# A decoder layer on eight cores: the sample unit in five parts, and projections with 30 places per supertile

**Profile.** One profiled execution on the slowest core, in us unless ns is written; L12 is line 12 of the kernel. 1 busy time (PEld: TensorE's weight loads), 2 busy tenths in 40 slices (PEclk: granted clock), 3 DMA queues, 4 the chain that ended last, 5 costly groups with the idle time before them and its releaser, 6 DMA issues.

```text
span 3544.3 us, 74189 instructions; the slowest of 8 cores (3500.9 to 3544.3 us)
## 1 busy us (share of the span) xinstructions
PE 2973.7 (84%) x24824; PEld 1735.1 (49%) x24824; DVE 1968.8 (56%) x3482; ACT 1361.2 (38%) x2042; POOL 509.1 (14%) x452
## 2 busy tenths in 40 slices
PE   0788878778768778888888888997999999999997
PEld 0455555555545455554555555544444444444444
DVE  0456654556657556656666666543456456455444
ACT  0444444444424444543455444422233233233221
POOL 2011111111112111110111010112201301211300
PEclk9899988899979889999999999998999999999998
DMA  9388776687696695757645343436443343343343
GB/s 164 82 157 142 137 144 127 128 156 142 107 217 118 113 159 87 133 101 146 120 76 109 61 103 73 99 136 147 127 155 110 134 156 115 116 167 101 123 173 118
DMA packets 165048, 450.16 MB, mean 127 GB/s; under 512 B 25651, under 2 KB 77107, under 8 KB 147387
## 3 DMA queue, kind: packets, MB, share of 16 engines
q0 software_dynamic: 74112, 195.45, 33.9%
q1 hardware_dynamic: 90575, 249.97, 23.2%
HBM read 577.82 MB, written 74.51 MB: 184 GB/s over the span
## 4 chain that ended last, share of the span: by engine, by line
PE 58%; DMA 12%; DVE 11%; issue 11%; ACT 6%; another core or an unknown queue 1%; DVEq 1%; POOL 0%; ACTq 0%; SPq 0%; POOLq 0%
PE ps_pair L475 27%; PE ps_pair L826 9%; DMA sb_Xb<-pool,sb_ptT 8%; PE ps_pair L683 6%; PE ps_pair L571 2%; PE ps_pair L717 2%; PE ps_pair L595 2%; DVE sb_smx L1438 2%; PE ps_one L742 2%; DMA sb_w_fs<-w_d 1%; PE ps_one L611 1%; PE ps_one L731 1%; PE ps_pair L721 1%; ACT sb_PTb L1026 1%; DVE sb_TG L1423 1%
## 5 line engine op out<-in xcount | busy, mean ns | idle before, releaser
L475 PE MATMUL ps_pair<-sb_h2Tb,sb_w_fs 128*128 128x512 bf16 (+1 forms) x3040 | 633.3, 370 | 30.2 <-DMA sb_w_fs<-w_d 17.5
L1707 POOL DMA_INDIRECT sb_Xb<-pool,sb_ptT x256 | 245.3, 958 | 1839.4 <-PE ps_pair L571 490.5
L475 PEld LDWEIGHTS ps_pair<-sb_h2Tb,sb_w_fs 128*128 128x128 bf16 x3040 | 289.3, 99 | 371.4 <-issue 50.6
L683 PE MATMUL ps_pair<-sb_ident,sb_Xb 128*128 128x128 bf16 x4096 | 299.9, 239 | 150.5 <-DMA sb_Xb<-pool,sb_ptT 94.9
L1339 DVE TENSOR_REDUCE sb_mx<-ps_pair 128x1 f32<-128x512 f32 (+2 forms) x576 | 331.3, 617 | 88.6 <-PE ps_pair L571 44.1
L1054 ACT ACTIVATE sb_Ps<-ps_pair,sb_sm_n 128x1024 bf16<-128x1024 f32 (+1 forms) x136 | 145.5, 1070 | 563.4 <-DVE sb_sm_n L1440 404.5
L683 PEld LDWEIGHTS ps_pair<-sb_ident,sb_Xb 128*128 128x128 bf16 x4096 | 275.9, 108 | 170.6 <-issue 166.3
L1066 ACT COPY sb_XT<-ps_pair 128x1024 bf16<-128x1024 bf16 x256 | 250.4, 1015 | 229.5 <-PE ps_pair L683 189.7
L1026 ACT ACTIVATE sb_PTb<-ps_pair 128x1024 bf16<-128x1024 f32 x320 | 286.0, 899 | 131.9 <-PE ps_pair L595 73.2
L1179 DVE TENSOR_TENSOR sb_aT<-sb_SIL,ps_pair 128x512 bf16<-128x512 f32 (+1 forms) x198 | 126.9, 643 | 361.5 <-ACT sb_SIL L1146 358.1
L826 PE MATMUL ps_pair<-sb_w_f,sb_aT 128*128 128x512 bf16 x1452 | 318.4, 379 | 4.3 <-DVE sb_aT L1179 4.3
(11 more groups left out here) (214 smaller groups left out, 4232.8 us busy)
## 6 DMA issues: line engine op xcount, KB each, us to landing
sb_w_fs<-w_d SPq DMA_DIRECT2D x95, 1024.0 KB, 6.1
sb_xr<-xpT SPq DMA_DIRECT2D x64, 256.0 KB
sb_R<-xp SPq DMA_DIRECT2D x32, 512.0 KB, 4.6
yp<-sb_R SPq DMA_DIRECT2D x32, 512.0 KB, 6.1
w_d<-w_ff POOLq DMA_DIRECT2D x22, 512.0 KB
hT_d<-sb_hT SPq DMA_DIRECT2D x8, 1024.0 KB, 13.8
sb_wq<-w_ada POOLq DMA_DIRECT2D x32, 256.0 KB
sb_hT<-hT_d SPq DMA_DIRECT2D x8, 1024.0 KB
```

Of the source, the lines that this page charges most:

```text
L475: m = h.matmul(o, lhs(kc), rhs(kc), start=kc == 0, stop=kc == KC - 1)
L683: m = h.transpose(o[:, j * 128:(j + 1) * 128], X[:, j * KVL + kc * 128:j * KVL + (kc + 1) * 128], ident[:])
L1707: h.indirect_dma_start(out=Xb[m % NXB][:, :], out_offset=None, in_=pool_d[g][:, :], in_offset=bass.IndirectOffsetOnAxis(ap=ptT[0:NPG, 2 * ...
```

**Old kernel.**

| what | us |
|---|---|
| time, median of 3 runs | 3731.75 |
| the runs | 3549.88, 3842.11, 3731.75 |
| span of the profiled execution (slowest core) | 3544.3 |
| spans of its 8 cores | 3500.9 to 3544.3 |
| TensorE busy | 2973.7 (84%) |
| VectorE busy | 1968.8 (56%) |
| ScalarE busy | 1361.2 (38%) |
| GpSimd busy | 509.1 (14%) |

**Computes.**

```python
# per layer, for the prompt group and for the sample group, with the same weights
ada = ada_terms(c, w_ada, b_ada)                       # shift, scale, gates
h = x * (1 + ada[1]) + ada[0]
z = h @ w_in                                           # 1024 -> 4256
q_lat, kv_lat, kr, conv_in, gates = split(z)
q = (rms_norm(q_lat, q_norm_g) @ w_uq)                 # 8 heads of 64 + 32 (rotary)
c_kv = rms_norm(kv_lat, kv_norm_g); k_rope = apply_rope(kr)
b_g, c_g, v_c = split(conv_in); u = c_g * v_c
cy = short_conv(u, conv_w)                             # 3 taps: sum over k of u[t + k] * conv_w[k]
# prompt: causal attention over 2048 positions, keys and values from c_kv @ w_ukv
# sample: 16384 past positions in 128 pages per row, from a paged latent cache
def step(carry, pid):                                  # online softmax, page by page
    m, l, acc = carry
    c = cache_kv_latent[layer, pid]; kr = cache_k_rope[layer, pid]
    s = scores(c, kr)                                  # q_abs . c + q_r . kr, scaled
    m_new = maximum(m, max(s)); corr = exp(m - m_new); p = exp(s - m_new)
    acc = acc * corr + p @ c
    return (m_new, l * corr + sum(p), acc)
mix = (sigmoid(g_a) * (o @ w_oa) + sigmoid(g_c) * ((b_g * cy) @ w_oc)) @ w_o
x = layer_norm(ALPHA * x + g1 * mix)
h2 = x * (1 + sc2) + sh2
f = (silu(h2 @ w_ff1) * (h2 @ w_ff3)) @ w_ff2
x = layer_norm(ALPHA * x + g2 * f)
# also returned: c_kv, k_rope and the last two conv inputs
```

**Change tried.** A unit of the sample attention is cut into five parts instead of three: page transposes of the next unit's first tile; weights; values; page transposes of the second tile with the rotary columns; scores of the next unit, and at a pair's end the turned result. Values thus come before the next unit's scores. The projections yield at 30 places per supertile instead of 19, with 300 parts over 240 places; in attention 380 parts lie over the same 336 places. The convolution taps of VectorE, two channels and six instructions at a time before, are put singly or in twos between other work. One wait is added ahead of the fill of Vst on GpSimd.

```diff
@@ -329,11 +329,11 @@
...
     def second_half(nt):
         if nt == TS:
-            return (("uq", 0), ("uq", 1), ("cv", 3), ("qb", 0), ("uq", 2), ("qb", 1), ("uq", 3), ("b", 0), ("b", 1), ("qb", 2), ("qb", 3), ("b", 2), ("b", 3))
+            return (("uq", 0), ("uq", 1), ("cv", 3), ("qb", 0), ("uq", 2), ("qb", 1), ("uq", 3), ("b", 0), ("qb", 2), ("b", 1), ("qb", 3), ("b", 2), ("b", 3))
         return (("uq", 0), ("cv", 3), ("b", 0), ("b", 1), ("qb", 0), ("b", 2), ("b", 3))
 
     def yields_at(nt):
-        return (2, 3, 5, 7, 8, 9, 11, 12) if nt == TS else ()
+        return (1, 2, 3, 5, 7, 8, 10, 12) if nt == TS else ()
 
@@ -377,18 +377,18 @@
...
 
 
-    N_THIRD = 3 * NUNIT
-    H_PROJ = 3 * (NUNIT * 60 // 136)
-    Y_PROJ = 19 * NS
+    N_PART = 5 * NUNIT
+    H_PROJ = 5 * (NUNIT * 60 // 136)
+    Y_PROJ = 30 * NS
     Y_PRE = 16
     Y_ATT = Y_PRE + len(blks)
 
-    def weave(steps, third, h0, h1, n_yield):
+    def weave(steps, part, h0, h1, n_yield):
         y, k = 0, h0
...
             y += 1
             while k < h0 + (h1 - h0) * y // n_yield:
-                third(k)
+                part(k)
                 k += 1
@@ -470,6 +470,10 @@
...
             m.then_inc(ps_full, 1)
 
+        def count_again(*k):
+            n_full[0] += 1
+            filled_at[k] = n_full[0]
+
         def mm(o, lhs, rhs, KC):
@@ -487,23 +491,30 @@
...
                     m = h.matmul(o[:, 0:QL], hTp[:, kc, ts_], w_in1[:, kc, 0:QL], start=kc == 0, stop=kc == 7)
                 filled(m)
+                yield
                 o = open1("zk", p, t)
...
             def conv(j):
                 o = open2("cv", p, j)
+                n_full[0] -= 1
                 for c in range(2):
+                    if c:
+                        yield
                     c0 = CONV0 + CD * (c + 1) + j * 128
                     m = mm(o[:, c * 512:c * 512 + n], lambda kc: w_in1[:, kc, c0:c0 + 128], lambda kc: hTp[:, kc, 0:n], 8)
+                count_again("cv", p, j)
                 filled(m)
 
             for t in range(nt):
-                latents(t)
+                yield from latents(t)
                 yield
             for j in range(3):
-                conv(j)
+                yield from conv(j)
                 yield
             for t in range(nt):
+                if p and t == 2:
+                    yield
                 h.wait_ge(nb_rdy, tile0(p) + t + 1)
@@ -521,8 +532,10 @@
...
                                 m = h.matmul(o[a * 64:(a + 1) * 64, c * 512:c * 512 + n], w_kv[:, kc, hh * 128:hh * 128 + QKN], nT[:, 3 + kc, 0:n], start=kc == 0, stop=kc == 1, skip_group_check=True)
                     filled(m)
-                yield
+                    yield
                 for t in range(nt):
+                    if t == 2:
+                        yield
                     o = open1("V", p, t)
@@ -544,7 +557,7 @@
...
                     filled(m)
                 elif what == "cv":
-                    conv(t)
+                    yield from conv(t)
                 elif what == "b":
@@ -667,21 +680,21 @@
...
                 filled(m)
 
-        def sample_pages(i):
+        def sample_pages(i, a):
             pr, k = unit(i)
...
                 return
             n = page_unit(i)
-            for a in range(2):
-                h.wait_ge(xb_ld[(2 * n + a) % NXB], 16 * ((2 * n + a) // NXB + 1))
-            for a in range(2):
-                X = Xb[(2 * n + a) % NXB]
-                for kc in range(2):
-                    open1("xt", i, a, kc)
-                    o = bank_bf("xt", i, a, kc)
-                    for j in range(TOK):
-                        m = h.transpose(o[:, j * 128:(j + 1) * 128], X[:, j * KVL + kc * 128:j * KVL + (kc + 1) * 128], ident[:])
-                    filled(m)
+            h.wait_ge(xb_ld[(2 * n + a) % NXB], 16 * ((2 * n + a) // NXB + 1))
+            X = Xb[(2 * n + a) % NXB]
+            for kc in range(2):
+                open1("xt", i, a, kc)
+                o = bank_bf("xt", i, a, kc)
+                for j in range(TOK):
+                    m = h.transpose(o[:, j * 128:(j + 1) * 128], X[:, j * KVL + kc * 128:j * KVL + (kc + 1) * 128], ident[:])
+                filled(m)
+            if a == 0:
+                return
             open1("xr", i)
@@ -741,6 +754,9 @@
...
                     m = h.matmul(o[a * 64:(a + 1) * 64, 0:KVL], PTs[:, j, a * 64:(a + 1) * 64], x, start=j == 0, stop=j == n - 1, skip_group_check=True)
             filled(m)
+
+        def sample_turned(i):
+            pr, k = unit(i)
             if k == NU:
@@ -847,23 +863,24 @@
...
         sample_queries()
 
-        def third(k):
-            i = k // 3
-            if k % 3 == 1:
+        def part(k):
+            i, more = k // 5, k // 5 + 1 < NUNIT
+            if k % 5 == 1:
                 sample_weights(i)
-            elif k % 3 == 0:
-                if i + 1 < NUNIT:
-                    sample_pages(i + 1)
-            else:
-                if i + 1 < NUNIT:
+            elif k % 5 == 2:
+                sample_values(i)
+            elif k % 5 == 4:
+                if more:
                     sample_scores(i + 1)
-                sample_values(i)
+                sample_turned(i)
+            elif more:
+                sample_pages(i + 1, k % 5 // 3)
 
         sample_scores(0)
-        weave((y for p in range(1, NS + 1) for y in proj(p)), third, 0, H_PROJ, Y_PROJ)
+        weave((y for p in range(1, NS + 1) for y in proj(p)), part, 0, H_PROJ, Y_PROJ)
         h.wait_ge(*last_out[7])
         small.remove(7)
-        weave(attention(), third, H_PROJ, N_THIRD, Y_ATT)
+        weave(attention(), part, H_PROJ, N_PART, Y_ATT)
         small.append(7)
@@ -945,12 +963,15 @@
...
                 up(h.copy(out=cg[j % 2][:, 0:n], in_=dbl("cv", p, j)[:, 0:n]), cg_rdy)
 
+            yield
             gate(0)
-            yield
-            gate(1)
             yield
             h.wait_ge(rinv_rdy, p + 1)
             for t in range(nt):
+                if t == 2:
+                    yield
+                    gate(1)
+                    yield
                 if p > 1:
@@ -963,9 +984,13 @@
...
             after()
             up(h.copy(out=krb[:, 0:nt, :], in_=krt[:, 0:nt, :]), krb_rdy)
+            if nt < TS:
+                gate(1)
+            yield
             gate(2)
             yield
             if p:
+                yield
                 yield
@@ -1055,15 +1084,14 @@
...
             up(h.activation(out=sm_c[par][:, :], in_=sm_n[1 - par if k else par][:, :], func=AF.Exp, bias=sm_n[par][:, 0:1], scale=-1.0), s_corr)
 
-        def sample_pages(i):
+        def sample_pages(i, a):
             pr, k = unit(i)
...
                 return
             h.wait_ge(*full("s", i - 1))
-            for a in range(2):
-                h.wait_ge(*full("xt", i, a, 1))
-                after()
-                out(h.copy(out=XT[a][:, 1, :, :].rearrange("p t k -> p (t k)"), in_=bank_bf("xt", i, a, 1)), "xt", i, a, 1)
+            h.wait_ge(*full("xt", i, a, 1))
+            after()
+            out(h.copy(out=XT[a][:, 1, :, :].rearrange("p t k -> p (t k)"), in_=bank_bf("xt", i, a, 1)), "xt", i, a, 1)
 
@@ -1077,17 +1105,17 @@
...
             modulate(1, kc)
 
-        def third(k):
-            i = k // 3
+        def part(k):
+            i = k // 5
             if i + 1 < NUNIT:
-                if k % 3 == 0:
-                    sample_pages(i + 1)
-                elif k % 3 == 2:
+                if k % 5 in (0, 3):
+                    sample_pages(i + 1, k % 5 // 3)
+                elif k % 5 == 4:
                     sample_weights(i + 1)
 
         sample_weights(0)
-        weave((y for p in range(1, NS + 1) for y in proj(p)), third, 0, H_PROJ, Y_PROJ)
-        weave(attention(), third, H_PROJ, N_THIRD, Y_ATT)
+        weave((y for p in range(1, NS + 1) for y in proj(p)), part, 0, H_PROJ, Y_PROJ)
+        weave(attention(), part, H_PROJ, N_PART, Y_ATT)
 
@@ -1228,6 +1257,14 @@
...
                 up(copy(Us[:, :, :, 0:2], csi[:]))
 
+            def tap(j, k):
+                u, cv = U[:, j, k:k + n], cvt[j % 2][:, 0:n]
+                after(1)
+                if k:
+                    up(h.scalar_tensor_tensor(out=cv, in0=u, scalar=convw[:, j, k:k + 1], in1=cv, op0=ALU.mult, op1=ALU.add))
+                else:
+                    up(h.tensor_scalar(out=cv, in0=u, scalar1=convw[:, j, 0:1], scalar2=None, op0=ALU.mult))
+
             def conv_in(j):
@@ -1238,13 +1275,20 @@
...
 
             for j in range(3):
+                if p and j == 2:
+                    tap(0, 0)
+                yield
                 conv_in(j)
                 yield
             for t in range(nt):
+                if p and t == 2:
+                    yield
                 h.wait_ge(*full("nT", p, t))
...
                 out(copy(nTp[:, :, t * 128:(t + 1) * 128], bank_bf("nT", p, t)[:, 0:KR0].rearrange("p (j q) -> p j q", q=128)), "nT", p, t)
             if p:
```

(53 more changed lines are left out.)

**After the run.** Run time went up by 6.9%.

| | before | after |
|---|---|---|
| time, median of 4 runs each, us | 3654.97 | 3783.80 |
| all runs, us | 3549.88, 3842.11, 3731.75, 3578.20 | 3783.10, 3824.31, 3784.49, 3782.21 |
| span of the profiled execution, us | 3544.3 | 3781.6 |
| last projection matmul (from the tile `hT`), us | 968.5 | 1058.8 |
| last gate matmul of the merges (same tile), us | 2424.0 | 2666.3 |

The kernel became slower: 1.0689 times before, 95% interval 1.0645 to 1.0734. In some executions the cores of one die run longer at a lower granted clock; every ratio in this document leaves these out, the medians do not.

What follows compares the result with a forecast made beforehand. No engine is full where the change acts; waits between engines bound it. Gains of 60 (gathers), 30 (score banks), 20 (VectorE) and 15 (clock) less 35 make 90 us off 3550 us: predicted 3462 us, range 3395 to 3530.

Steps and rivals of the forecast that it cites:

- the terms against the change: Sample units: values one fifth after weights may find PTs late, scores two fifths after weights instead of two thirds; 35 us back.
- the score banks: Projections and attention: page transposes in halves ask for fewer banks at once, cutting waits for sb_Ps; 30 us, an estimate.
- the gathers' wait: Page transposes in projections and attention: earlier values release gathers sooner, saving 60 of 95 us.
- the finer places: Projections: a VectorE less late behind taps or long parts, XR and its like, 20 us; clock 0.92, 15 us.
- The way to slower that it named: Softmax chain no longer fits short fifths; 136 units lose 0.7 us net each, gathers held by traffic: 3645 us; chance 0.08.

**Why the prediction was wrong.**

It forecast 3462 us (3395 to 3530) and 3783.8 us came.

**The main cause of the loss is the order of the five parts.** In the new order TensorE reaches two products before other engines have made their operands, and a third wait opens behind the scores. With the order of the parts alone changed to page tile, weights, page tile, then scores and values together, all else of the change kept, the kernel took 3475.99 us, 0.978 times before, instead of 3783.8 us, 1.069 times. It splits in two:

- *Distances of one part.* The scores came one part behind the transposes of the second page tile, the values one part behind the transposes of the weights. Between them stood one piece of other work, too little for the copies of the turned pages (XT by ScalarE and VectorE, XR by VectorE) and of the turned weights (PTs by VectorE). VectorE came to XR 1.4 us and to PTs 2.3 us after the transposes, mostly busy with other work; ScalarE was idle but needed 1.01 us for its copy. TensorE lost 209.3 us to these three from 90 to 1000 us, at most 3.8 us at a time. With both distances at two parts the copies of VectorE were about as late, the waits were 24.6 us, and the ratio went from 1.0689 to 1.0121. With only the page tile moved, three parts ahead of the scores, it was 1.0246.
- *Values ahead of the scores.* Behind the scores, the values product (about 1.04 us) kept TensorE busy while maximum and exponential held the score banks. With values moved back behind the scores, in the order with the longer distances, the ratio went from 1.0121 to 0.978, and the waits for the exponential's result (Ps) from 1000 to 2330 us from 148.0 to 56.3 us. In every kernel with values ahead, 1547 to 1607 us lay between the last projection matmul and the last gate matmul; in the three with values behind (the kernel before among them), 1455 to 1460 us.

All kernels of the study, with TensorE's waits over the whole profiled execution in us (P0 and P1 are the page transposes of the two tiles of the next unit, W those of the weights, V values, S scores) and the granted clock of the profiled core from 90 us to the last projection matmul and from there to the last gate matmul:

| places; order | ratio | XR, XT, PTs | Ps | gathers | clock |
|---|---|---|---|---|---|
| 19; P0 P1, W, S V (before) | 1 | 72.7 | 110.9 | 94.9 | 0.90, 0.94 |
| 30; P0, W, V, P1, S (the change) | 1.0689 | 315.5 | 157.9 | 22.3 | 0.93, 0.91 |
| 19; P0, W, V, P1, S | 1.0827 | 280.9 | 194.5 | 18.7 | 0.88, 0.93 |
| 30; P0, P1, W, V, S | 1.0246 | 107.3 | 193.5 | 55.4 | 0.94, 0.90 |
| 30; P0, W, P1, V, S | 1.0121 | 69.6 | 199.1 | 46.8 | 0.96, 0.91 |
| 30; P0, W, P1, nothing, S V | 0.978 | 92.6 | 69.2 | 65.9 | 0.96, 0.95 |
| 30; P0 P1, W, S V | 0.9739 | 32.8 | 86.2 | 84.8 | 0.94, 0.93 |
| 19; P0 P1, W, V S | about 1.036 | 115.2 | 217.9 | 66.9 | 0.90, 0.92 |

**The step that failed: the terms against the change.** The prediction named the danger, values one fifth behind the weights and scores two fifths ahead of them, and put 35 us on it. It left out the shortest distance, from the second page tile to the scores, altogether: the sum holds no term for it. That one alone accounts for 118.4 us of waits in the projections (62.9 for XR, 55.5 for XT), and undoing it for most of the 200 us or so that both distances cost. For the distance from weights to values the times do not decide (1.0164 to 1.0329 and 1.0066 to 1.0176 overlap); the waits for PTs, 78.7 us against 14.2, say that it cost too. Nor did the sum hold a term for what the values product had covered behind the scores, 3.4% of the time.

**Wrong in sign: the score banks.** The prediction gave 30 us for their earlier release. It went by one row of 28.0 us; over all lines, the waits for Ps made 110.9 us before, more than those for gathers. They rose to 157.9 us, and to 158 to 218 us in every kernel with values ahead.

**Right: the gathers' wait. Not shown: that it was time to be won.** The prediction said that an earlier values product would let the gathers start earlier and save 60 of 95 us of waiting. It saved 72.6 us (94.9 to 22.3). But no run took this wait away without adding others. The kernel before with only values and scores exchanged had 28 us less of it and took about 3677 us in its two quickest runs, against some 3550. The fastest kernel of the study still waited 84.8 us for gathers.

**Right in kind, too small: the finer places.** The prediction gave 20 us for a VectorE that is less late and 15 us for the clock. With the 30 places, the single taps and the new order in the projections, but three parts, the projections ended 93 us earlier (875.6 instead of 968.5 us) and the kernel was 0.9739 times before. Of the 93 us, TensorE's idle time made 65 and its busy time 28, the granted clock there going from 0.90 to 0.94. In the changed kernel this gain was covered: the five parts without it were at 1.0827, with it at 1.0689.

**The way to slower that it named came in part**, with the chain from scores to values no longer fitting the short fifths, at 8% and 3645 us. The gathers were not held by traffic, as that way had it, and the largest of the new waits, for XT and XR, is outside the chain that it named. Per unit it is 240 us / 136 = 1.8 us, not 0.7.

In ratios: 2.6% gained by the places, 0.4% between three and five parts in a good order (the intervals 0.9693 to 0.9785 and 0.9742 to 0.9818 overlap, so this is not told from nothing), 3.4% lost by values ahead of the scores, 5.7% by the distances. Each ratio is against the kernel before on the same chip, but not all were measured on one chip.

**Not separated: waits and clock.** Moving values behind the scores shortened the stretch from the last projection matmul to the last gate matmul by 98 us. TensorE's idle time fell there by 41 us and its busy time by 58, for the same work, with the granted clock at 0.95 instead of 0.91. So the order is shown as the cause, but more than half of what values ahead of the scores cost here was not standing still: TensorE was busy for longer, by the estimate in the last section mostly at the lower clock.

The Trainium skill, page "Perfetto Trace Analysis", section "Matmuls" under "Optimizing Tensor Performance", says that independent matmul groups should go through different PSUM banks so that another engine empties one while the next group runs. The trace agrees with a condition: the ring of six banks was there all along, and the waits for Ps went from 148.0 to 56.3 us with the 1.04 us product moved behind the scores.

**What to carry to other kernels.**

When engines run fixed orders woven together, write down for each product what TensorE does between the producer of its operands and itself, in microseconds, and set it against the other engine's delay and copy; cutting a unit into more parts shortens these distances even if no work is added. Before an operation is moved earlier, ask what it covered where it stood. Test the halves of such a change apart: here one half was worth 2.6% and was buried under the other.

**What the runs showed of the hardware that was not expected.**

The granted clock did not follow the idle share of a stage. In the projections TensorE's idle share rose from 22% (203 of 910 us) to 28% (279 of 990 us), and the clock from 0.90 to 0.93; in the attention stage it rose from 16% to 21%, and the clock fell from 0.94 to 0.91. These are means over two levels, 1.2 and 2.4 GHz.

Over the eight kernels the clock went with two things, on all eight cores of each. In the projections it was 0.88 to 0.91 in the three kernels with 19 places and 0.92 to 0.96 in the five with 30. From there to the last gate matmul it was 0.93 to 0.95 in the three with values behind the scores and 0.90 to 0.93 in the five with values ahead. The waits for gathers are not what held it down in the projections: the kernel with five parts and 19 places had none from 90 to 1000 us, and the lowest clock of all. Which waits do, no run isolates.

The stretch from the last projection matmul to the last gate matmul with values ahead (core 1) and, below it, behind the scores (core 5), in the order page tile, weights, page tile, scores; the columns are start:end, length, busy us of TensorE, its weight loads, VectorE, ScalarE and GpSimd, clock, DMA share and GB/s:

```profile
899.00:2458.00 1559.00, 1254.88 (x12324) 784.15 (x12321) 903.20 (x1746) 650.38 (x916) 217.12 (x231) 0.91 0.57 106
890.00:2350.00 1460.00, 1197.14 (x12311) 749.32 (x12310) 895.37 (x1746) 648.16 (x914) 215.66 (x231) 0.95 0.62 113
```

The work is the same and takes 58 us less of TensorE's time; the clock alone would give 1254.88 - 1254.88 x 0.91 / 0.95 = 53 us (an estimate). Between the kernel before and the changed one, the fall from 0.94 to 0.91 would explain 1114.8 x 0.94 / 0.91 - 1114.8 = 37 us of the 68 us of extra busy time in the attention stage (an estimate); the rest stays open, and the two profiles are of different cores.

By the Trainium skill, page "TensorE: Matmul & The Clock Gate", Part 1, the clock depends on how busy TensorE has lately been. A mean idle share over a stage of 900 us, as in these rows, was not enough to tell its direction.
